# A hybrid backbone on eight cores: low weight parts on VectorE alone, modulation products dealt out anew, q copies moved ahead

## The chip, the cores and the metric

The kernel runs on one Trainium2 chip, as one program on its 8 cores. The metric is the device time of the slowest core in microseconds. Three runs of the kernel before took 724.49, 724.79 and 725.54 us, so the median is 724.79. No data passes between the cores; each computes the columns of the latent grid that it owns, with the neighbours that it needs for them.

## The reference

There are 512 latent tokens (an 8 x 64 grid), 256 context tokens, model width 1024, and two layers. Layer 0 mixes by a gated convolution, layer 1 by neighbourhood attention (16 heads) over a window of the grid and all context keys. Each layer ends with a squared-ReLU MLP of width 4096. All inputs and weights are float32.

```
for layer i:
    sh1, sc1, gt1, sh2, sc2, gt2 = split(silu(c) @ ada_w[i] + ada_b[i])      # the same for c_ctx
    h = rmsnorm(x, norm1_g[i]) * (1 + sc1) + sh1
    layer 0: b, g, v = split(h @ w_in);  y = (b * conv3(g * v)) @ w_out
    layer 1: q, k, v = split(h @ w_qkv); y = softmax(q k / 8 + bias, window and context) v @ w_out
    x = x + gt1 * y
    h = rmsnorm(x, norm2_g[i]) * (1 + sc2) + sh2
    x = x + gt2 * (relu(h @ w1)**2 @ w2)
out = rmsnorm(x, final_g)
```

The context tokens pass through the same weights in layer 0, and in layer 1 they give keys and values only.

## The kernel before

**Units.** The weights come as 192 units of 128 x 1024 float32 (512 KB), each loaded by one DMA that SyncE issues. In order: 24 units of the convolution's input (U_CONV_IN; three to a tile of 128 channels: c gate, v, b gate), 8 of its output (U_CONV_OUT = 24), 64 of the first MLP (U_MLP0 = 32; four chunks, each a first half of 8 units of w1 and a second half of 8 units of w2), 8 of the values (U_V = 96), 8 of the queries (U_Q = 104), 8 of the keys (U_K = 112), 8 of the attention's output, and 64 of the second MLP. The loop `for ev in EVENTS` (L877 for TensorE, L1079 for ScalarE, L1464 for VectorE) runs a list written by `schedule()` (L186), the same on each engine; an engine waits by semaphores only.

**Three passes.** Up to the values, and for the keys, a product is made in three passes with operands in fp32r: weight and activation are each split in a high part (rounded) and a low part (the rest), and high x high, low x high and high x low are added in PSUM (`narrow_units`, L749; L760 are its matmuls, 24 to a unit). For the weights ScalarE makes w_hi by a copy (`split_hi`, L920) and then w_lo = raw - w_hi is made. Units 0 to 3 and 24 to 103 have w_lo from VectorE. In units 4 to 23 GpSimd makes 320 of the 1024 columns and VectorE 704, in the key units GpSimd 384 and VectorE 640 (`split_columns`, L130; L572 and L1149). There are four slots for split weights (SPLITS) and the splits are made three units ahead (AHEAD), so w_hi of a unit waits until TensorE is through with the unit four before. A raw place is loaded anew when its w_lo is done. The queries, the attention's output and the second MLP need no split (`wide_unit`, L794).

**The start.** In the first four units TensorE goes through START_STEPS (L73) while the eight tiles of the first norm are made one after another, each by a step of `first_norm` (ScalarE L962, VectorE L1205). The first 16 columns of 128 of the modulation come from TensorE (`terms`, L637, and `sums`, L648); their weights (ada_pe) are loaded among the first units.

**Modulation products.** The other 80 columns of 128 (tiles) are summed on VectorE: one instruction a tile and condition (c and, for the first 48, c_ctx) multiplies the tile by a row of silu values and sums (`ada_product`, L1153, L1163). That makes 128 products. Tiles come by SyncE's DMAs into five slots (`ada_load`, L524); a load waits until the slot's products are done. `ada_per_unit` (L160) says how many products VectorE makes in each unit, after its split and before its residual; ADA_START products lie in the first norm, at its steps 5, 6 and 7. When the eight tiles of a group are there, `ada_group` (L1171) adds the bias. SyncE's list goes by units too: at unit u first the weight loads whose place is free by then, then the tiles for the products up to u and five more.

**The MLP.** In a first half each unit ends with VectorE's product by the inverse norm (L1268), ScalarE's relu and two squares (L1007, L1010 g_hi, L1011), and GpSimd's g_lo (L594). The second half's units read all eight tiles of g in turn, so their first unit waits for the last g_hi and g_lo, and end with a residual on VectorE (L1311).

**Values and queries.** Eight value units are turned tile by tile on TensorE (`v_turn`, L787) and copied back by ScalarE and VectorE in turns. The last four turns stand among the query units, one behind each. The queries' two halves are summed in PSUM, copied with the scale by ScalarE (QS, L1054) and brought into place by eight small matmuls (`q_sum`, L805), in banks 6 and 7 of PSUM, from which VectorE copies them (L1396). The first q sum stands behind the fifth query unit and its turn, the second behind the first key unit.

Of the kernel before, what the change touches and what calls it, by code (L numbers as in the profile page):

```python
# [141 lines left out]
LO_DVE = [u for u in SPLIT_UNITS if split_columns(u) < D]

# [12 lines left out]
ADA_START = 4  # L156
# [3 lines left out]
def ada_per_unit(u):  # L160

    if u < FIRST or U_CONV_OUT - 3 <= u < U_CONV_OUT:
        return 1 if u < U_CONV_OUT - 1 else 0
# [4 lines left out]
    if u < U_MLP0 + KT:
        return 2
    if u < U_V - KT:  # L170
        return 2 if u % 3 == 0 else 1
    return 0
# [49 lines left out]
def bank_plan():  # L222
# [14 lines left out]
    for ev in EVENTS:  # L237
# [32 lines left out]
        elif what == "q_sum":  # L270
            use(("q_sum", ev[1]), "dve", 6 + ev[1])
# [20 lines left out]
def build(nc, wts, adas, xh, xk, params, consts, rpb, out):  # L292
# [97 lines left out]
    with ExitStack() as es:  # L390
# [15 lines left out]
        hi_done, lo_pool, lo_done, units_done = sems("hi_done lo_pool lo_done units_done")  # L406
# [33 lines left out]
        def wait_split(engine, u):  # L440

            if u in LO_POOL:
                engine.wait_ge(lo_pool, LO_POOL.index(u) + 1)
            if u in LO_DVE:
                engine.wait_ge(lo_done, LO_DVE.index(u) + 1)
# [116 lines left out]
        def _(pool):  # L562
# [5 lines left out]
            def split_lo(u):  # L568
                if u not in LO_POOL:
                    return  # L570
                pool.wait_ge(hi_done, SPLIT_UNITS.index(u) + 1)
                pool.tensor_tensor(*lo_parts(u, 0, split_columns(u))).then_inc(lo_pool, 1)  # L572
# [42 lines left out]
        def _(pe):  # L615
# [7 lines left out]
            def start():  # L623
# [293 lines left out]
        def _(act):  # L917
# [112 lines left out]
            def unit(u):  # L1030
                split_hi(u + FIRST if u < FIRST else split_next(u))
# [18 lines left out]
                elif u < U_K:  # L1050
                    half, kq = divmod(u - U_Q, 4)
                    if kq == 3:
                        act.wait_ge(units_done, u + 1)
                        act.activation(QS[:, half, :], bank(("q", half)), ACT.Copy, scale=ATTN_SCALE).then_inc(act_free, 1)  # L1054
# [612 lines left out]
```

## Time and profile before

| | |
|---|---|
| runs | 724.49, 724.79, 725.54 us |
| the profiled execution | 723.82 us, span of its slowest core 721.9 us |
| spans of the 8 cores | 719.7 to 721.9 us, granted TensorE clock 0.983 to 0.986 |
| TensorE | busy 700.3 us (97%), 3686 matmuls |
| VectorE | busy 464.4 us (64%); products L1163 181.1 us (128 at 1415 ns), w_lo L1149 128.0 us (105 at 1220 ns) |
| ScalarE | busy 271.1 us (38%); w_hi L930 1051 ns each, relu L1007 472 (two a unit), squares L1010 573 and L1011 556 |
| GpSimd | busy 98.8 us (14%); w_lo L572 30.2 us (21 at 1438 ns), g_lo L594 39.7 us (32 at 1239 ns) |
| VectorE, product by the inverse norm L1268 | 619 ns each |
| DMA | 156.6 MB, mean 217 GB/s |

Engines are PE (TensorE's matmuls), PEld (its weight loads), DVE (VectorE), ACT (ScalarE), POOL (GpSimd) and SPq (SyncE's queue of DMA issues). Times are microseconds from the span's start, on the slowest core. A line such as L760 is a line of the kernel. An entry in brackets says how long an engine was idle before an instruction and which event ended that. PEclk is the clock granted to TensorE as a share of 2.4 GHz, so 0.50 is its lower level, 1.2 GHz.

### The profile page before, as it was taken

The page shows a single profiled execution, that of the slowest core. Times are in us where ns is not written, and L with a number is a line of the kernel's source. Part 1 is how long each engine was busy: PE and PEld are TensorE (multiplying, and loading weights), DVE is VectorE, ACT ScalarE, POOL GpSimd, SP SyncE. Part 2 cuts the span into 40 slices and gives each one's busy share as a digit, 9 for nine tenths or more (in the row PEclk, how much of TensorE's full clock was granted, in tenths as well). Part 3 has the DMA queues.
Part 4 walks back from the last instruction along what each step waited for, and adds up shares of the span by engine and source line. Part 5 has one row for each costly group of instructions (what it writes and reads, how often), then busy time and mean ns, then how long its engine had stood idle before and what let it go on. Part 6 is the DMA issues. An engine that isn't in the chain of part 4 may idle for free.

```text
span 721.9 us, 9855 instructions; the slowest of 8 cores (719.7 to 721.9 us)
## 1 busy us (share of the span) xinstructions
PE 700.3 (97%) x3686; PEld 590.4 (82%) x3686; DVE 464.4 (64%) x770; ACT 271.1 (38%) x457; POOL 98.8 (14%) x82
## 2 busy tenths in 40 slices
PE   9689999999999799999999999999999999999996
PEld 5568999999999699999999999999999598754333
DVE  4558999999969987679766876676642444430002
ACT  5323332334535521553145423554423533322112
POOL 0001443413002200121002200220020311000000
PEclk9998999999999989999999999999999999999999
DMA  8997686868436774457558997854349864899970
GB/s 246 334 308 239 205 237 207 282 204 276 145 99 196 205 224 152 146 171 231 181 177 251 254 309 205 251 157 121 113 125 318 263 221 115 244 323 330 324 273 15
DMA packets 42958, 156.61 MB, mean 217 GB/s; under 512 B 4768, under 2 KB 5152, under 8 KB 42784
## 3 DMA queue, kind: packets, MB, share of 16 engines
q1 hardware_dynamic: 42768, 155.24, 69.6%
q0 software_dynamic: 144, 0.75, 0.4%
q8 instruction: 29, 0.48, 0.3%
q14 instruction: 17, 0.14, 0.1%
HBM read 155.71 MB, written 0.26 MB: 216 GB/s over the span
## 4 chain that ended last, share of the span: by engine, by line
PE 85%; DVE 6%; SPq 4%; DMA 3%; issue 1%; ACT 1%; POOL 0%; DVEq 0%; ACTq 0%
PE ps L760 63%; PE ps L799 9%; PE ps L781 5%; DVE ada_products L1163 3%; SPq L537 3%; DMA ada_tiles<-adas 3%; PE ps L805 2%; PE ps L670 1%; DVE w_lo L1149 1%; PE ps L873 1%; PE ps L857 1%; PE ps L701 1%; SPq L522 1%; PE ps L863 0%; ACT v_rows L1021 0%
## 5 line engine op out<-in xcount | busy, mean ns | idle before, releaser
L1163 DVE CUSTOM_DVE_ANT_0 ada_products<-ada_tiles,silu_rows 128x1024 f32<-128x1024 f32 x128 | 181.1, 1415 | 5.9 <-DMA ada_tiles<-adas 3.0
L760 PE MATMUL ps<-h_hi,w_hi 128*128 128x442 f32 (+1 forms) x480 | 175.4, 368 | 0.1
L760 PE MATMUL ps<-h_hi,w_lo 128*128 128x442 f32 (+1 forms) x480 | 174.3, 366 | 0.0
L760 PE MATMUL ps<-h_lo,w_hi 128*128 128x442 f32 (+1 forms) x480 | 173.9, 365 | 0.0
L930 ACT ACTIVATE w_hi<-raw_own 128x1024 fp32r<-128x1024 f32 x105 | 109.6, 1051 | 118.5 <-PE ps L760 108.8
L1149 DVE TENSOR_TENSOR w_lo<-raw_own,w_hi 128x1024 fp32r<-128x1024 f32 (+2 forms) x105 | 128.0, 1220 | 16.9 <-ACT w_hi L930 16.5
L760 PE MATMUL ps<-g_hi,w_hi 128*128 128x440 f32 x320 | 117.5, 367 | 2.9 <-ACT g_hi L1010 2.9
L760 PE MATMUL ps<-g_lo,w_hi 128*128 128x440 f32 x320 | 117.0, 366 | 1.7 <-POOL g_lo L594 1.7
L760 PE MATMUL ps<-g_hi,w_lo 128*128 128x440 f32 x320 | 117.1, 366 | 0.0
L760 PEld LDWEIGHTS ps<-h_hi,w_hi 128*128 128x128 f32 x480 | 90.3, 189 | 8.5 <-issue 1.5
L760 PEld LDWEIGHTS ps<-h_lo,w_hi 128*128 128x128 f32 x480 | 90.5, 189 | 7.2
L760 PEld LDWEIGHTS ps<-h_hi,w_lo 128*128 128x128 f32 x480 | 90.5, 188 | 7.0 <-issue 0.2
L594 POOL TENSOR_TENSOR g_lo<-relu,g_hi 128x440 fp32r<-128x440 f32 x32 | 39.7, 1239 | 265.2 <-ACT relu L1011 265.2
L760 PEld LDWEIGHTS ps<-g_hi,w_hi 128*128 128x128 f32 x320 | 61.0, 191 | 7.7 <-ACT g_hi L1010 3.5
L760 PEld LDWEIGHTS ps<-g_lo,w_hi 128*128 128x128 f32 x320 | 60.7, 190 | 7.0 <-POOL g_lo L594 2.7
L760 PEld LDWEIGHTS ps<-g_hi,w_lo 128*128 128x128 f32 x320 | 60.8, 190 | 3.9
L1007 ACT ACTIVATE relu<-scaled_by_inverse 128x184 f32<-128x184 f32 x64 | 27.2, 472 | 74.4 <-DVE scaled_by_inverse L1268 74.4
L1311 DVE SCALAR_TENSOR_TENSOR x_kept<-ps,ada,x_kept 128x184 f32<-128x184 f32 x80 | 32.1, 442 | 27.4 <-PE ps L760 26.3
L1268 DVE TENSOR_TENSOR scaled_by_inverse<-ps,inv_rows 128x442 f32<-128x442 f32 x32 | 19.8, 619 | 44.5 <-PE ps L760 42.9
L1407 DVE TENSOR_TENSOR normed_queries<-ps,ada 128x256 f32<-128x256 f32 x4 | 1.7, 424 | 70.2 <-PE ps L805 70.2
L572 POOL TENSOR_TENSOR w_lo<-raw_own,w_hi 128x320 fp32r<-128x320 f32 (+1 forms) x21 | 30.2, 1438 | 85.5 <-ACT w_hi L930 85.4
L1268 DVE TENSOR_TENSOR scaled_rows<-ps,inv_rows 128x442 f32<-128x442 f32 x16 | 9.7, 618 | 34.7 <-PE ps L760 27.1
(191 smaller groups left out, 684.2 us busy)
## 6 DMA issues: line engine op xcount, KB each, us to landing
raw_own<-wts SPq DMA_DIRECT2D x120, 512.0 KB, 5.5
ada_tiles<-adas SPq DMA_DIRECT2D x80, 512.0 KB, 4.9
ada_pe<-adas SPq DMA_DIRECT2D x16, 512.0 KB, 18.4
raw_w<-wts SPq DMA_DIRECT2D x14, 512.0 KB, 14.0
raw_h<-wts SPq DMA_DIRECT2D x14, 512.0 KB, 16.2
raw_ada<-wts SPq DMA_DIRECT2D x12, 512.0 KB, 9.0
raw_g<-wts SPq DMA_DIRECT2D x9, 512.0 KB, 13.6
raw_x<-wts SPq DMA_DIRECT2D x9, 512.0 KB, 17.0
```

Source lines behind the costliest of these rows:

```text
L537: sp.dma_start(ADP[j][:, :, :], adas[ADA_PE[j]].rearrange("p (k n) -> p k n", k=KT)).then_inc(adp_in[k], 16)
L572: pool.tensor_tensor(*lo_parts(u, 0, split_columns(u))).then_inc(lo_pool, 1)
L594: pool.tensor_tensor(GL[:, s, :], AA[:, s % 2, :], GH[:, s, :].bitcast(F32), ALU.subtract).then_inc(g_lo, 1)
L760: mm = pe.matmul(dst[:, 0:tok], narrow(split, u)[:, k, :], act_[:, k, 0:tok], start=(k == 0 and pass_ == 0), stop=(k == KT - 1 and pass_ = ...
L781: mm = pe.matmul(bank(("v", 4 * half + c))[:, 0:TOK + 2], wide(split, u)[:, kk, c * P:(c + 1) * P], h[:, k, 0:TOK + 2], start=(k == 0 and ...
L799: mm = pe.matmul(dst[kk * NQ:(kk + 1) * NQ, :], queries[:, k0 + kk, :], raw[:, kk, :], start=first, stop=last)
L930: act.activation(WH[:, u % SPLITS, :], RAWS[PLACE_OF[u][0]][:, :], ACT.Copy).then_inc(hi_done, 1)
L1007: ins = act.activation(RR[:, s % 2, a:b], RV[:, s % 2, a:b], ACT.Relu, bias=RV[:, s % 2, TOK + cond:TOK + cond + 1])
L1149: dve.tensor_tensor(*lo_parts(u, split_columns(u), D)).then_inc(lo_done, 1)
L1163: dve.tensor_tensor_reduce(JUNK[:, :], AR[:, n % ADA_SLOTS, :], CB[:, cond, :], 1.0, 0.0, ALU.mult, ALU.add, ACC[:, cond, tile:tile + 1]). ...
L1268: dve.tensor_tensor(dst, src[:, 0:TOK + 2], INV[:, :], ALU.mult).then_inc(dve_free, 1)
L1311: ins = dve.scalar_tensor_tensor(X[:, k, a:b], y[:, a:b], ADA[:, 0, cond, gate + k:gate + k + 1], X[:, k, a:b], ALU.mult, ALU.add)
```

## The change

1. All w_lo are made by VectorE, 1024 columns each; GpSimd's part and its semaphore go.
2. ADA_START goes from 4 to 2: product 0 is made at step 6 of the first norm and product 1 at step 7, units 0 to 3 make 1, 1, 2 and 2 products instead of 1 each, and SyncE issues one tile, not two, before it goes on with the weights.
3. In the first MLP a unit of a first half makes one product and one of a second half two; before, it was two in the first half of chunk 0, and then two in each third unit and one in the others, up to the last second half, which has none. Group 5 (the gate of the first MLP's residual) thus is complete only in the second half of chunk 0, and its bias is added column by column.
4. The last four v turns go behind the first key unit, so that five query units stand together; the q sums use banks 0 and 1; ScalarE makes a q copy ahead of the weight splits of that step, and two of these (key units 0 and 1) are made at the fourth query unit.
5. `warm_up` gets its bank as a parameter; the bank stays 7.

```diff
-LO_POOL = [u for u in SPLIT_UNITS if split_columns(u) > 0]
-LO_DVE = [u for u in SPLIT_UNITS if split_columns(u) < D]
...
-ADA_START = 4
+ADA_START = 2
...
-    if u < FIRST or U_CONV_OUT - 3 <= u < U_CONV_OUT:
+    if u < FIRST:
+        return (1, 1, 2, 2)[u]
+    if U_CONV_OUT - 3 <= u < U_CONV_OUT:
         return 1 if u < U_CONV_OUT - 1 else 0
...
-    if u < U_MLP0 + KT:
-        return 2
     if u < U_V - KT:
-        return 2 if u % 3 == 0 else 1
+        return 1 if (u - U_MLP0) % (2 * KT) < KT else 2
...
-    ev.append(("unit", U_Q))
-    for p in range(4, PAIRS):
-        ev += [("unit", U_Q + p - 3), ("v_turn", p)]
-    ev += [("q_sum", 0)] + [("unit", u) for u in range(U_Q + 5, U_K + 1)] + [("q_sum", 1)]
+    ev += [("unit", u) for u in range(U_Q, U_Q + 5)] + [("q_sum", 0)]
+    ev += [("unit", u) for u in range(U_Q + 5, U_K + 1)] + [("v_turn", p) for p in range(4, PAIRS)] + [("q_sum", 1)]
...
-            use(("q_sum", ev[1]), "dve", 6 + ev[1])
+            use(("q_sum", ev[1]), "dve", ev[1])
...
             for u in range(U_V):
-                if u + AHEAD >= FIRST:
-                    split_lo(u + AHEAD)
...
-            pool.wait_ge(ada_set, len(ADA_TILES) // KT)
+            pool.wait_ge(ada_set, len(ADA_TILES) // KT + KT - 1)
...
             def unit(u):
-                split_hi(u + FIRST if u < FIRST else split_next(u))
+                if U_Q <= u < U_K and (u - U_Q) % 4 == 3:
+                    half = (u - U_Q) // 4
+                    act.wait_ge(units_done, u + 1)
+                    act.activation(QS[:, half, :], bank(("q", half)), ACT.Copy, scale=ATTN_SCALE).then_inc(act_free, 1)
+                if not U_Q + 2 <= u <= U_Q + 3:
+                    split_hi(u + FIRST if u < FIRST else split_next(u))
+                if u == U_Q + 3:
+                    split_hi(split_next(u - 1))
+                    split_hi(split_next(u))
...
-                dve.tensor_tensor(*lo_parts(u, split_columns(u), D)).then_inc(lo_done, 1)
+                dve.tensor_tensor(*lo_parts(u)).then_inc(lo_done, 1)
...
-                    if tile >= 2 * KT and tile % KT == KT - 1:
-                        ada_group(tile // KT, ACC[:, :, tile - 7:tile + 1], ada_conds(tile))
+                    if tile // KT == 5:
+                        ada_group(tile, 1, ada_conds(tile))
+                    elif tile >= 2 * KT and tile % KT == KT - 1:
+                        ada_group(tile - 7, KT, ada_conds(tile))
...
-                    for op in {KT - 3: (0,), KT - 2: (1,), KT - 1: (2, 3)}.get(k, ()):
+                    for op in {KT - 2: (0,), KT - 1: (1,)}.get(k, ()):
                         ada_product(op)
...
-                        if u == U_MLP0 + KT:
+                        if i == 0:
                             dve.wait_ge(ada_set, groups_done[0])
```

## Rows read from the trace of the kernel before

**Rows 1.** TensorE's waits over the run: total us, times, longest

```profile
PE ps L760 <- ACT g_hi L1010: 2.9, 1, 2.9
```

**Rows 2.** The chain that ended last: start us, us, what

```profile
30.72 18.17 DMA ada_tiles<-adas
...
63.03 140.28 PE ps L760 x684
...
252.57 267.89 PE ps L760 x1321
```

**Rows 3.** TensorE's timeline at the start: start us, us, operation [idle before]

```profile
27.62 1.08 PE L644 MATMUL ps<-ada_pe,silu_c 128*32 128x128 f32 x32 [1.15 <-DMA ada_pe<-adas]
...
46.62 0.50 PE L653 MATMUL ps<-pick,ada_parts 128*128 128x2 f32 x4
...
48.61 1.08 PE L644 MATMUL ps<-ada_pe,silu_c 128*32 128x128 f32 x32
52.24 0.67 PE L670 MATMUL ps<-h_hi,w_hi 128*128 128x456 f32 x2 [2.55 <-ACT h_hi L973]
```

**Rows 4.** VectorE's timeline at the start

```profile
43.23 0.17 DVE L1214 TENSOR_TENSOR ada<-ps,params 128x4 f32<-128x4 f32 x1 [1.13 <-PE ps L653]
...
45.19 0.82 DVE L1230 SCALAR_TENSOR_TENSOR h_lo<-normed,ada,h_hi 128x200 fp32r<-128x200 f32 x2 [0.58 <-ACT h_hi L973]
49.03 1.23 DVE L1163 CUSTOM_DVE_ANT_0 ada_products<-ada_tiles,silu_rows 128x1024 f32<-128x1024 f32 x1 [3.02 <-DMA ada_tiles<-adas]
```

**Rows 5.** Windows of 2 us: length, busy by engine, PEclk, DMA share, GB/s

```profile
54.00:56.00 2.00, 2.00 (x9) 1.85 (x8) 1.11 (x6) 0.17 (x1) 0.00 (x0) 0.50 0.98 322
...
254.00:256.00 2.00, 2.00 (x7) 1.81 (x6) 2.00 (x2) 0.46 (x1) 0.00 (x0) 0.50 0.71 145
```

**Rows 6.** Modulation tile 2: its issue, then KB and us to landing

```profile
42.12 0.70 SPq L531 DMA_DIRECT2D ada_tiles<-adas  x1
...
ada_tiles<-adas SPq DMA_DIRECT2D x1, 512.0 KB, 19.1
```

**Rows 7.** VectorE's timeline in the convolution

```profile
88.57 0.35 DVE L1277 TENSOR_TENSOR conv_u<-ps,conv_c 128x200 f32<-128x200 f32 x1
...
89.41 0.87 DVE L1149 TENSOR_TENSOR w_lo<-raw_own,w_hi 128x704 fp32r<-128x704 f32 x1
...
96.07 1.42 DVE L1293 SCALAR_TENSOR_TENSOR conv_y<-conv_u,params,conv_y 128x457 f32<-128x457 f32 x2
...
98.13 0.88 DVE L1149 TENSOR_TENSOR w_lo<-raw_own,w_hi 128x704 fp32r<-128x704 f32 x1
...
103.09 0.37 DVE L1277 TENSOR_TENSOR conv_u<-ps,conv_c 128x200 f32<-128x200 f32 x1
```

**Rows 8.** VectorE's timeline in chunk 0 of the MLP

```profile
212.87 0.62 DVE L1268 TENSOR_TENSOR scaled_by_inverse<-ps,inv_rows 128x442 f32<-128x442 f32 x1 [5.50 <-PE ps L760]
213.40 1.22 DVE L1149 TENSOR_TENSOR w_lo<-raw_own,w_hi 128x1024 fp32r<-128x1024 f32 x1
214.53 1.22 DVE L1163 CUSTOM_DVE_ANT_0 ada_products<-ada_tiles,silu_rows 128x1024 f32<-128x1024 f32 x1
...
215.79 2.05 DVE L1163 CUSTOM_DVE_ANT_0 ada_products<-ada_tiles,silu_rows 128x1024 f32<-128x1024 f32 x1
...
248.65 0.62 DVE L1268 TENSOR_TENSOR scaled_by_inverse<-ps,inv_rows 128x442 f32<-128x442 f32 x1
...
260.13 0.80 DVE L1311 SCALAR_TENSOR_TENSOR x_kept<-ps,ada,x_kept 128x184 f32<-128x184 f32 x2 [0.97 <-PE ps L760]
261.28 1.23 DVE L1149 TENSOR_TENSOR w_lo<-raw_own,w_hi 128x1024 fp32r<-128x1024 f32 x1 [0.35 <-ACT w_hi L930]
```

**Rows 9.** TensorE's timeline around the queries

```profile
563.22 1.94 PE L799 MATMUL ps<-raw_own,h_q 128*64 128x512 f32 x8
...
571.16 1.10 PE L805 MATMUL ps<-consts,q_halves 128*128 128x64 f32 x8 [0.65 <-DVE v L1502]
...
580.66 0.45 PE L760 MATMUL ps<-h_hi,w_hi 128*128 128x442 f32 x1
```

More of the change, by code:

```diff
@@ L404, in build @@
         w_in = [sem(f"w_in_{kind}{n}") for kind, n in PLACES]
-        hi_done, lo_pool, lo_done, units_done = sems("hi_done lo_pool lo_done units_done")
+        hi_done, lo_done, units_done = sems("hi_done lo_done units_done")
         act_free, dve_free = sems("act_free dve_free")
@@ L440, in wait_split @@
         def wait_split(engine, u):
[L442 to L445, printed above, removed]
+            engine.wait_ge(lo_done, SPLIT_UNITS.index(u) + 1)
         def wait_landed(engine, u):
@@ L450, in wait_landed, with lo_parts @@
             engine.wait_ge(w_in[place], 16 * (USES[place].index(u) + 1))
-        def lo_parts(u, a, b):
-            return (WL[:, u % SPLITS, a:b], RAWS[PLACE_OF[u][0]][:, a:b], WH[:, u % SPLITS, a:b].bitcast(F32),
-                    ALU.subtract)
+        def lo_parts(u):
+            return WL[:, u % SPLITS, :], RAWS[PLACE_OF[u][0]][:, :], WH[:, u % SPLITS, :].bitcast(F32), ALU.subtract
         def split_next(u):
@@ L565, in _ @@
             pool.memset(CSI[:, :, :], 0.0).then_inc(ones_set, 1)
[L568 to L572, printed above, removed]
             for u in range(U_V):
-                if u + AHEAD >= FIRST:
-                    split_lo(u + AHEAD)
                 if u == U_CONV_OUT + 1:
@@ L627, in start @@
                 claim(("inv", 0))
-                warm_up(4)
+                warm_up(4, 7)
                 pe.wait_ge(ones_set, 3)
@@ L658, in start @@
                     silu_rows(b)
-                warm_up(4)
+                warm_up(4, 7)
                 mean_squares(0)
@@ L690, in start, with warm_up @@
                         products(k, WL, HH, us)
-            def warm_up(times):
+            def warm_up(times, b):
                 for _ in range(times):
-                    pe.matmul(PS[:, 7, :], ONES[:, :], free(ONES[:, 0:1], [[0, 4], [1, P]]), start=True, stop=True,
+                    pe.matmul(PS[:, b, :], ONES[:, :], free(ONES[:, 0:1], [[0, 4], [1, P]]), start=True, stop=True,
                               skip_group_check=True)
@@ L1050, in unit @@
                 elif u < U_K:
[L1051 to L1054, printed above, removed]
+                    pass
                 elif u < U_OUT:
@@ L1145, in split_lo @@
             def split_lo(u):
-                if u not in LO_DVE:
+                if u is None:
                     return
                 dve.wait_ge(hi_done, SPLIT_UNITS.index(u) + 1)
-                dve.tensor_tensor(*lo_parts(u, split_columns(u), D)).then_inc(lo_done, 1)
+                dve.tensor_tensor(*lo_parts(u)).then_inc(lo_done, 1)
             groups_done = [0]
@@ L1167, in ada_product, with ada_group @@
                     dve.engine_nop().then_inc(ada_used, 1)
-                    if tile >= 2 * KT and tile % KT == KT - 1:
-                        ada_group(tile // KT, ACC[:, :, tile - 7:tile + 1], ada_conds(tile))
-            def ada_group(group, src, conds):
-                layer, col = divmod(group * KT, 48)
+                    if tile // KT == 5:
+                        ada_group(tile, 1, ada_conds(tile))
+                    elif tile >= 2 * KT and tile % KT == KT - 1:
+                        ada_group(tile - 7, KT, ada_conds(tile))
+            def ada_group(tile, count, conds):
+                layer, col = divmod(tile, 48)
                 for cond in conds:
-                    ins = dve.tensor_tensor(ADA[:, layer, cond, col:col + KT], src[:, cond, :],
-                                            PAR[:, PC_AB + group * KT:PC_AB + (group + 1) * KT], ALU.add)
+                    ins = dve.tensor_tensor(ADA[:, layer, cond, col:col + count], ACC[:, cond, tile:tile + count],
+                                            PAR[:, PC_AB + tile:PC_AB + tile + count], ALU.add)
                 ins.then_inc(ada_set, 1)
```

10 lines of the change are left out of this document (removed).

## The prediction

> **What bounds the kernel now.** The busy line says TensorE 97%, so I looked for the few places where TensorE does nothing, and then at what held it there. First view, the waits of TensorE: beside the arrival of the first tables (which the change leaves alone) two stand out, 2.6 us for the normalised input at L670 [rows 3] and 2.9 us for g_hi at L760 [rows 1]. Second view, the chain of waits: it leaves TensorE for a modulation tile that lands at 30.72 + 18.17 = 48.9 us and releases VectorE's first product; afterwards it is almost all L760, at 140.28 / 684 = 0.2051 us a matmul in the convolution (24 to a unit: 4.92 us) and 267.89 / 1321 = 0.2028 in the MLP (4.87 us) [rows 2]. So a microsecond counts only where TensorE idles or waits its turn, and VectorE matters where it is the one that holds it. Third view, the timelines there.
>
> Place A, the start. TensorE ends its modulation matmuls at 48.61 + 1.08 = 49.69 and starts the next at 52.24 [rows 3]. VectorE could have gone on at 45.19 + 0.82 = 46.01, but its next instruction is product 0, which waits 3.02 us for its tile [rows 4]. After that gap the granted clock is 0.50, its 1.2 GHz level [rows 5]; after a gap of 1.15 us it was not (32 small matmuls took 1.08 us, as at 48.61) [rows 3].
>
> Place B, the join between the halves of MLP chunk 0. VectorE's round per unit there is (248.65 - 212.87) / 7 = 5.11 us, above TensorE's 4.87, since it makes two products a unit and GpSimd's g_lo stretches the second from 1.22 to 2.05 [rows 8]. TensorE finishes unit 33 at 212.87; eight units further (41) would be 212.87 + 8 x 4.87 = 251.8, and it is 260.13 [rows 8]. The join costs 8.3 us: some 6 of waiting, the rest unit 41 at a granted clock of 0.50 [rows 5].
>
> Place C, the queries: from 563.22 to 580.66 [rows 9] eight query units, four turns, two q sums and one key unit, with a wait of 0.65 us for VectorE's copy [rows 9] and switches between kinds of matmul.
>
> **The change part by part.** All is worked against the profiled execution (723.82 us; span 721.9). The median of the runs is 724.79, 0.97 us more, and that is added at the end.
>
> *1. Product 0 goes behind step 6 of the first norm, product 1 behind step 7.* A step takes VectorE from 43.23 to 46.01, 2.78 us, and h_hi is made just before h_lo begins, 45.19 - 43.23 = 1.96 us in [rows 4]. Step 6 can begin when TensorE's sums of step 6 are out, 46.62 + 0.50 = 47.1 [rows 3]; h_hi is there at 49.1, before TensorE is through at 49.69. So the gap of 2.55 us goes, and the slow clock with it. What is late next: step 7. Product 0 (tile landed at 48.9) takes VectorE from 49.9 to 51.1, step 7's h_lo is done at 51.1 + 2.78 = 53.9, and TensorE, having done some ten matmuls since 50.9, waits about 0.5 us for it at 53.4. From 49.69 there are 32 matmuls of 0.2051, the sums at 0.4 and this wait: 49.69 + 6.6 + 0.4 + 0.5 = 57.2 instead of 63.03 [rows 2]. Gain 5.8 us, if the fourth unit's low part is there: w_hi of unit 4 waits for unit 0 (about 54.4), so w_lo ends at 54.5 + 1.05 (w_hi, the page's costliest groups) + 1.2 = 56.7. It is.
>
> *2. One tile less is loaded ahead of the weights (ADA_START).* Transfers land in order of issue. Tile 1 now stands behind the loads of units 5 to 9, just ahead of tile 2. Tile 2 was issued at 42.12 and landed 19.1 later, at 61.2 [rows 6]; from tile 0 (48.9) to it are seven landings, 1.76 us each. So tile 1 lands at 61.2 - 1.76 = 59.5. VectorE wants it behind w_lo of unit 4, at 56.7, and stands 2.8 us. Queued behind it on VectorE: the gating of unit 1, w_lo of unit 5 and all that follows; TensorE waits for these. From 59.5: product 1.26, gating 0.84, w_lo 1.13 [rows 7, 8]: w_lo of unit 5 is ready at 62.9, and TensorE is through unit 4 at 57.2 + 4.9 = 62.1. It waits 0.9. Until w_lo of unit 8 VectorE then has seven products (8.8), w_lo 6, 7 and 8 (3.4), gating 2 and 4 (2.06 + 0.84) and one g_lo in the way (0.8): 62.9 + 15.9 = 78.8, about 79 with the semaphores; TensorE is there at 63.0 + 3 x 4.92 = 77.8 and waits 1.3. Cost 2.2 us, so 5.8 - 2.2 = 3.6 remain. These waits I hold too short for the clock, by the gap of 1.15 us [rows 3]. Bounds: 0 (all eaten) to 5.8.
>
> *3. Low parts of units 4 to 23 and of the key units all on VectorE.* A unit's w_lo goes from 704 columns (0.87 busy at 89.41 [rows 7], 0.80 to the next instruction) to 1024 (1.13). A triple of units asks of VectorE 3 x 1.13 + 5 x 1.26 + 0.84 + 2.06 (96.07 to 98.13) [rows 7, 8] + 0.8 for one g_lo that stretches a product (2.05 against 1.22 [rows 8]) = 13.4 us. Before it was 103.09 - 88.57 = 14.5 [rows 7], since GpSimd's three subtractions stretched what ran beside them. TensorE takes 3 x 4.92 = 14.8. So past unit 8 VectorE gains 1.4 us a triple on TensorE, and more waits shouldn't come. The Trainium skill ("SBUF — State Buffer", the terms and the section "Who interferes with whom") says that of the engines only VectorE and GpSimd contend, through one port pair, and the loser is blocked for the other's whole instruction; the trace has a milder price, 0.83 us for a g_lo, where the rule would take its full 1.24. By the rule a triple would be 0.4 us longer, and tile 1's delay would cost 2.6 instead of 2.2. In the key stage VectorE has over 2 us of idle time a unit, which hides 0.33.
>
> *4. One product in units of the MLP's first halves, two in the second.* First half: 0.53 + 1.13 + 1.26, a g_lo at 0.8 and on odd units the small adds at 0.3: 4.0 of 4.87. VectorE waits for TensorE, so the lag of place B isn't built up; unit 39's g_lo follows TensorE by 0.62 + 2 x 0.47 + 0.57 + 0.56 + 1.24 = 3.9 us (VectorE, four times ScalarE, GpSimd, by the page's means), and TensorE wants it after 7/8 of a unit, 4.3, and at its third pass, 4.6. Second half: w_lo starts when ScalarE has made w_hi, 261.28 - 260.13 = 1.15 us behind TensorE [rows 8]; with 1.15 for it, two products at 1.26 and 0.1 the residual stands 4.9 us behind, with the single-column adds 5.1, against TensorE's 4.87. But each unit's w_lo waits for TensorE anew, so the lag doesn't add up and stays near 0.3. Nobody waits for it: w_lo is needed two units later. The gain is the 8.3 us of place B; bounds 5.5 (the slow clock comes back through another wait) and 8.3.
>
> *5. Queries.* From 563.22 (1.94 for two units' matmuls [rows 9]; 0.88 a unit behind one another, as eight of them in 7.02 in the chain's last part): five units 4.4, q sum 0.84, three units 2.65, key unit 4.9, four turns 1.8, q sum 0.84, switches 0.2: 563.22 + 15.6 = 578.8 against 580.66. The first q copy (ScalarE) is needed at 567.6; it can begin at 563.22 + 4 x 0.88 = 566.7, about when ScalarE is through its turn copies, and takes 0.6. The first key unit's low part is ready 1.05 + 1.2 behind it, at 569.6, and needed at 571.2. Gain 1.9 us; bounds 0.6 (the one wait) and 2.9.
>
> Sum: 3.6 + 8.3 + 1.9 = 13.8. 723.82 - 13.8 = 710.0; at the median 711.0. All bounds at their poor end: 724.79 - 6.1 = 718.7; at their good end 724.79 - 17.0 = 707.8.
>
> **Rivals.**
> *R1, VectorE keeps the start's gain:* tile 1 lands later than 59.5, or a triple costs the old 14.5, so that nothing is caught up and the 3.6 is lost: 714.6. For it: 2.8 us of standing at the worst place. Against: the triple's sum.
> *R2, the clock falls after the two short waits:* each like unit 41, which took 260.13 - 252.57 = 7.6 us [rows 2, 8] for 4.9, so 2.7 each and 5.4 in all: 716.4. Against: the 1.15 us gap. The Trainium skill ("TensorE: Matmul & The Clock Gate", part 1) has the clock fall after idle time and come back only after steady work, which both drops bear out [rows 5]; by it one of these waits could fall wrong, and that is why R2 stands here.
> *R3, transfers become the bound in the third chunk:* tiles there serve one product, so two a unit and a weight are 24 x 512 KB in eight units, 12.6 MB in 39 us = 323 GB/s; the queue moved 322 when its share was 0.98 [rows 5]. At a tenth less it is 4.3 us late, if the five tile slots don't cover it: 715.3.
> *R4, slower: what stretches VectorE isn't GpSimd.* If products and low parts in the convolution stay as long as the stretched one (2.05 for 1.22), a triple is 3 x 1.9 + 5 x 2.16 + 2.9 = 19.4, and 6.7 triples are (19.4 - 14.8) x 6.7 = 31 us late: 711.0 + 31 = 742. It turns the sign from a triple of 14.8 + 13.8 / 6.7 = 16.9 on. Against: at 214.53 the product is 1.22 while ScalarE and transfers work [rows 8].
>
> **How the numbers follow.** Forecast 72%, R1 10%, R2 7%, R3 6%, R4 3%, and 2% that gains and losses cancel. The forecast's own range is 708 to 714; to hold R1, R2 and most of R3 I take 707 to 717. A measurement tells 0.2% (1.4 us) from no change. Forecast and R1 to R3 are all faster by more: 94% with some allowance, same 2%, slower 4%.
>
> **What would show it.** Right: TensorE's wait for h_hi at L670 under 1 us and a granted clock of 1.00 from 50 to 60; VectorE standing some 2.8 us for a modulation tile near 57; TensorE waiting for w_lo near 62 and 78, about 2 us together; conv_u at L1277 every 13.4 us until VectorE has caught up; no wait for g_hi in the first chunk, and full clock there; the second key unit 15.6 us behind the first query unit. Wrong: TensorE waiting for w_lo in each triple (R1, R4), a clock of 0.50 between 60 and 85 (R2), VectorE waiting for tiles in chunk 2 (R3), or two products in a second half that delay the next first half.

## The result, and the profile after

The changed kernel takes 712.29 us (median; 711.93 to 712.75) against 724.79 before: 12.5 us less. The ratio is 0.9826, 95% interval 0.9807 to 0.9845. The forecast was 711.0. (In some comparisons below two or more cores were held back in part of the runs, by some 12 us or more, so times there are of the undisturbed runs; where e9, e10 and e11 ran, the granted clock lay near 0.9 for every kernel, the one before too, at 760.95 us, and only what lies ahead of the clock's fall to 0.81, at 58.8 us or later, is read.)

The page of the profiled execution (712.75 us; span 710.0 on core 3; the other cores 707.8 to 709.1):

```profile
PE 696.6 (98%) x3686; PEld 589.8 (83%) x3686; DVE 456.5 (64%) x784; ACT 271.4 (38%) x457; POOL 62.2 (9%) x54
...
L1136 DVE CUSTOM_DVE_ANT_0 ada_products<-ada_tiles,silu_rows 128x1024 f32<-128x1024 f32 x128 | 165.9, 1296 | 4.4 <-DVE ada_sums L1136 1.9
...
L1122 DVE TENSOR_TENSOR w_lo<-raw_own,w_hi 128x1024 fp32r<-128x1024 f32 x105 | 130.4, 1244 | 10.6 <-ACT w_hi L898 10.2
```

VectorE took over all of GpSimd's subtractions (its w_lo rise from 128.0 to 130.4 us), and yet it is busy 8 us less, since a product now lasts 1296 ns on the mean instead of 1415. TensorE's waits over the run (the longest eight of core 3; total us, times, longest):

```profile
PE ps L612 <- DMA ada_pe<-adas: 3.5, 2, 3.0
PE ps L677 <- DVE square_sums L1169: 1.4, 1, 1.4
PE ps L663 <- POOL epsilon L542: 1.0, 1, 1.0
PE ps L705 <- DVE squares_queries L1406: 1.0, 1, 1.0
PE ps L773 <- ACT sums L1048: 0.8, 1, 0.8
PE ps L831 <- DVE probs L1367: 0.6, 1, 0.6
PE ps L728 <- DVE w_lo L1122: 0.3, 1, 0.3
PE ps L638 <- DVE h_lo L1205: 0.3, 1, 0.3
```

The wait of [rows 1] for g_hi is gone, and so is the one for h_hi of [rows 3]. The chain shows the same (start, us, what):

```profile
28.93 1.93 PE ps L612 x32
...
81.02 120.45 PE ps L728 x588
...
206.32 303.89 PE ps L728 x1512
```

The last line answers to [rows 2]: the whole MLP is one unbroken piece, where it was broken at 252.57. The first line will matter below: 32 small matmuls in 1.93 us, where 1.08 is their time at full clock [rows 3].

To see where the 11.9 us of span went I cut each core's TensorE timeline at the same instructions. Start: to the last modulation matmuls (`terms(7)`). A: from there to unit 4, the rest of the first norm. B: to the mean squares of the first MLP, that is the convolution. C: to the mean squares after it, the first MLP. V: values. Q: first query unit to first scores. R: the rest.

| stage | before, 8 cores | after, 8 cores | core 4 before (slowest) | core 3 after (slowest) | difference |
|---|---|---|---|---|---|
| start | 48.6 to 50.4 | 48.0 to 52.0 | 48.61 | 51.95 | +3.34 |
| A | 11.3 to 14.4 | 8.73 to 8.76 | 14.42 | 8.75 | -5.67 |
| B | 140.10 to 140.15 | 140.05 to 142.33 | 140.12 | 140.60 | +0.48 |
| C | 318.9 to 320.1 | 311.14 to 311.15 | 319.54 | 311.15 | -8.39 |
| V | 40.53 | 40.53 | 40.53 | 40.53 | 0 |
| Q | 22.37 to 22.39 | 20.71 to 20.73 | 22.38 | 20.73 | -1.65 |
| R | 136.3 to 136.5 | 136.3 to 136.8 | 136.3 | 136.3 | 0 |

Three stages are shorter, B gives a little back, and the slowest core after the change is one that had a slow start, in a stretch that the change leaves alone.

*Stage A.* Core 0 comes to `terms(7)` at the time of core 4 before, so its timeline answers to [rows 3]:

```profile
48.62 1.08 PE L612 MATMUL ps<-ada_pe,silu_c 128*32 128x128 f32 x32
49.63 0.68 PE L638 MATMUL ps<-h_hi,w_hi 128*128 128x456 f32 x2
...
53.94 0.48 PE L638 MATMUL ps<-h_lo,w_hi 128*128 128x456 f32 x1 [0.30 <-DVE h_lo L1205]
...
57.38 0.37 PE L728 MATMUL ps<-h_hi,w_hi 128*128 128x456 f32 x1
```

TensorE goes on at once, waits 0.30 us for h_lo, and starts unit 4 at 57.38. The windows that answer to [rows 5] (core 3) are at full clock in both places (the column before the last two is PEclk):

```profile
54.00:56.00 2.00, 2.00 (x14) 1.85 (x13) 1.64 (x6) 0.54 (x2) 0.00 (x0) 1.00 1.01 322
...
254.00:256.00 2.00, 2.00 (x12) 1.88 (x11) 1.97 (x4) 1.06 (x1) 0.00 (x0) 1.00 0.83 258
```

*Stage B.* VectorE of core 3 in the convolution, which answers to [rows 7], with one g_lo of GpSimd:

```profile
61.46 1.23 DVE L1136 CUSTOM_DVE_ANT_0 ada_products<-ada_tiles,silu_rows 128x1024 f32<-128x1024 f32 x1 [1.02 <-DMA ada_tiles<-adas]
...
62.61 0.36 DVE L1252 TENSOR_TENSOR conv_u<-ps,conv_c 128x200 f32<-128x200 f32 x1
...
72.35 1.43 POOL L559 TENSOR_TENSOR g_lo<-conv_g,g_hi 128x440 fp32r<-128x440 f32 x1 [71.13 <-ACT g_hi L949]
72.72 2.15 DVE L1136 CUSTOM_DVE_ANT_0 ada_products<-ada_tiles,silu_rows 128x1024 f32<-128x1024 f32 x1
...
76.26 0.37 DVE L1252 TENSOR_TENSOR conv_u<-ps,conv_c 128x200 f32<-128x200 f32 x1
...
79.65 1.22 DVE L1122 TENSOR_TENSOR w_lo<-raw_own,w_hi 128x1024 fp32r<-128x1024 f32 x1
...
143.11 0.36 DVE L1252 TENSOR_TENSOR conv_u<-ps,conv_c 128x200 f32<-128x200 f32 x1
```

It stands for tile 1 first; then six triples take 143.11 - 62.61 = 80.5 us, 13.42 each. One product in each is stretched to 2.15, the one beside GpSimd's g_lo; low parts stay at 1.22. Core 1 starts unit 4 at 56.76, earliest of all, and pays most; its TensorE waits twice:

```profile
62.57 0.44 PE L728 MATMUL ps<-h_hi,w_hi 128*128 128x456 f32 x1 [0.71 <-DVE w_lo L1122]
...
78.79 0.45 PE L728 MATMUL ps<-h_hi,w_hi 128*128 128x456 f32 x1 [1.11 <-DVE w_lo L1122]
```

*Stage C.* In a first half VectorE is now ahead, and waits for TensorE (core 3; answers to [rows 8]):

```profile
211.02 0.62 DVE L1243 TENSOR_TENSOR scaled_by_inverse<-ps,inv_rows 128x442 f32<-128x442 f32 x1 [5.50 <-PE ps L728]
...
230.59 0.62 DVE L1243 TENSOR_TENSOR scaled_by_inverse<-ps,inv_rows 128x442 f32<-128x442 f32 x1 [1.94 <-PE ps L728]
235.44 0.62 DVE L1243 TENSOR_TENSOR scaled_by_inverse<-ps,inv_rows 128x442 f32<-128x442 f32 x1 [0.88 <-PE ps L728]
```

*Stage Q.* TensorE of core 3 (answers to [rows 9]): from the first query unit to the second key unit 568.79 - 552.98 = 15.8 us, 17.4 before.

```profile
552.98 1.94 PE L767 MATMUL ps<-raw_own,h_q 128*64 128x512 f32 x8
...
557.54 1.08 PE L773 MATMUL ps<-consts,q_halves 128*128 128x64 f32 x8
...
566.23 1.91 PE L759 MATMUL ps<-consts,v_rows 128*110 128x128 f32 x16
...
568.79 0.45 PE L728 MATMUL ps<-h_hi,w_hi 128*128 128x442 f32 x1
```

### The profile page after: what moved, and what is told of

Its sections match the earlier page's. It is cut to its first block, busy times and chain, and to the rows that moved or that the text cites. A ratio compares the mean times of both kernels' runs of the same rounds, so it can differ in the third digit from the quotient of the medians.

```text
span 710.0 us, 9813 instructions; the slowest of 8 cores (707.8 to 710.0 us)
## 1 busy us (share of the span) xinstructions
PE 696.6 (98%) x3686; PEld 589.8 (83%) x3686; DVE 456.5 (64%) x784; ACT 271.4 (38%) x457; POOL 62.2 (9%) x54
## 4 chain that ended last, share of the span: by engine, by line
PE 89%; DMA 5%; DVE 3%; SPq 1%; issue 1%; ACT 0%; DVEq 0%; ACTq 0%
PE ps L728 66%; PE ps L767 10%; PE ps L749 5%; DMA ada_pe<-adas 3%; DMA ada_tiles<-adas 3%; PE ps L773 2%; DVE ada_products L1136 1%; PE ps L841 1%; PE ps L825 1%; PE ps L638 1%; DVE w_lo L1122 1%; PE ps L669 1%; SPq L515 1%; PE ps L759 0%; PE ps L831 0%
## 5 line engine op out<-in xcount | busy, mean ns | idle before, releaser
L1136 DVE CUSTOM_DVE_ANT_0 ada_products<-ada_tiles,silu_rows 128x1024 f32<-128x1024 f32 x128 | 165.9, 1296 | 4.4 <-DVE ada_sums L1136 1.9
L1122 DVE TENSOR_TENSOR w_lo<-raw_own,w_hi 128x1024 fp32r<-128x1024 f32 x105 | 130.4, 1244 | 10.6 <-ACT w_hi L898 10.2
L1286 DVE SCALAR_TENSOR_TENSOR x_kept<-ps,ada,x_kept 128x184 f32<-128x184 f32 x80 | 32.1, 442 | 15.2 <-PE ps L728 12.9
L559 POOL TENSOR_TENSOR g_lo<-conv_g,g_hi 128x440 fp32r<-128x440 f32 x8 | 11.3, 1413 | 151.0 <-ACT g_hi L949 151.0
```

Source lines behind the costliest of these rows:

```text
L559: pool.tensor_tensor(GL[:, t, :], GF[:, t % 2, :], GH[:, t, :].bitcast(F32), ALU.subtract).then_inc(g_lo, 1)
L1122: dve.tensor_tensor(*lo_parts(u)).then_inc(lo_done, 1)
L1136: dve.tensor_tensor_reduce(JUNK[:, :], AR[:, n % ADA_SLOTS, :], CB[:, cond, :], 1.0, 0.0, ALU.mult, ALU.add, ACC[:, cond, tile:tile + 1]). ...
L1286: ins = dve.scalar_tensor_tensor(X[:, k, a:b], y[:, a:b], ADA[:, 0, cond, gate + k:gate + k + 1], X[:, k, a:b], ALU.mult, ALU.add)
```

## The experiments

**One part at a time.** Each of the first four kernels is the kernel before with one part of the change, all on one chip (before there: 722.94).

*e1: the dealing of products in the first MLP, with the bias column by column, and nothing else (the core of the edit).*

```diff
-    if u < U_MLP0 + KT:
-        return 2
     if u < U_V - KT:
-        return 2 if u % 3 == 0 else 1
+        return 1 if (u - U_MLP0) % (2 * KT) < KT else 2
...
```

> The kernel before, with the dealing of the products inside the first MLP alone (one a unit in first halves, two in second halves). Stages by TensorE's timeline on each core: S1 up to its last modulation matmuls, S2 from there to unit 4, S3 from unit 4 to the mean squares of norm 1, S4 to those of norm 2, S6 from the first query unit to the first scores. Theory T (separate places): the join of chunk 0 is cured by this part alone, S4 falls from 318.9-320.1 to 311.1-311.2 on every core, S2, S3 and S6 stay at 11.3-14.4, 140.1 and 22.4; total 716.5. Theory R (relief): what made room is that GpSimd's subtractions no longer stretch VectorE's work, so that it comes to the MLP early; then this part alone leaves a wait at the join, S4 above 315 and the total above 720.

Measured: 714.9 us, ratio 0.988 (0.9855 to 0.9906). C is 311.15 on each core, V and Q are as before, B too but for one core (140.60), A is 10.5 to 14.8 (11.3 to 14.4 in the profile of before), and the clock at the join of chunk 0 stays up (core 5):

```profile
254.00:256.00 2.00, 2.00 (x12) 1.87 (x11) 1.92 (x7) 0.00 (x0) 0.00 (x0) 1.00 0.69 246
```

So the dealing alone is worth the 8.4 us of C, two thirds of the gain, and needs none of the other parts.

*e2: the start alone (ADA_START 2, products at steps 6 and 7, 1, 1, 2, 2); GpSimd keeps its shares.*

```diff
-ADA_START = 4
+ADA_START = 2
...
-                    for op in {KT - 3: (0,), KT - 2: (1,), KT - 1: (2, 3)}.get(k, ()):
+                    for op in {KT - 2: (0,), KT - 1: (1,)}.get(k, ()):
...
```

> The kernel before, with the start alone (products 0 and 1 behind steps 6 and 7, 1, 1, 2, 2 in units 0 to 3, one tile ahead of the weights); GpSimd still makes 320 columns of w_lo in units 4 to 23. T: S2 falls to 8.7 on every core, and S3 rises from 140.1 to 141.5-143.5, because VectorE waits for tile 1 and its triple of 14.5 us catches up only 0.3 us a triple on TensorE's 14.8; S4 stays at 319-320; total 722.5 to 724. R: VectorE falls behind with each triple, TensorE waits for w_lo over and over, S3 above 145 and the total at or above 725.

Measured: 724.08 us, ratio 1.0011 (0.9998 to 1.0024): no gain. A is 9.0 on every core (8.7 expected), but B is 142.9 to 144.1. A and B together are 152.2 us on the mean of the cores. With the old start they are 152.3 in the profile of the kernel before, and 151.8, 150.8 and 151.5 in those of e1, e3 and e4, since A differs from one execution to the next. So what the start gains is all given back in the convolution. B lies above the 143.5 that T allowed on two cores (143.7 and 144.1), and the time just above T's 724; the bounds of R (145 and 725) are not reached.

*e3: the queries alone.*

```diff
-    for p in range(4, PAIRS):
-        ev += [("unit", U_Q + p - 3), ("v_turn", p)]
-    ev += [("q_sum", 0)] + [("unit", u) for u in range(U_Q + 5, U_K + 1)] + [("q_sum", 1)]
+    ev += [("unit", u) for u in range(U_Q, U_Q + 5)] + [("q_sum", 0)]
+    ev += [("unit", u) for u in range(U_Q + 5, U_K + 1)] + [("v_turn", p) for p in range(4, PAIRS)] + [("q_sum", 1)]
...
```

> The kernel before, with the order of the queries, q copies and turns alone; GpSimd still makes 384 columns of w_lo of the key units. T: S6 falls from 22.4 to 20.7 on every core, nothing else moves; total 723.1. R: the first key unit's low part, shared with GpSimd, comes too late for the early key unit, S6 stays above 21.5, total above 724.

Measured: 721.77 us, ratio 0.9981 (0.9965 to 0.9997). Q is 20.70 to 20.73 instead of 22.38, and B, C and V are as before. A is 9.3 to 11.3, though nothing was changed there: two cores happen not to wait for h_hi, and the others wait 1.5 us at most.

*e4: all low parts on VectorE, alone (`split_columns` returns 0).*

> The kernel before, with all low parts on VectorE alone. T: no change of the time (724 to 725.5): in S3 TensorE is the bound with and without it (140.1), and in chunk 0 no low part was GpSimd's; only VectorE's triple in the convolution falls from 14.5 to about 13.4 us. R: this part carries the gain, total at or below 721.

Measured: 723.35 us, ratio 1.0002 (0.9989 to 1.0015). B is 140.05 to 140.13; Q is 0.28 longer. With the late start VectorE is not late in the convolution, and what it gains there shortens nothing.

**Parts against each other.** The next four are the changed kernel with one thing altered (before there: 722.68).

*e5: GpSimd gets its shares back.*

```diff
-    return 0
+    if u < FIRST:
+        return 0
+    if u < U_CONV_OUT:
+        return 320
+    if u < U_Q:
+        return 0
+    return 384
...
```

> The changed kernel, with the low parts split between VectorE and GpSimd again (320 columns in units 4 to 23, 384 in the key units). T: VectorE's triple is 14.5 us again, so the lag from tile 1 isn't caught up and TensorE waits for w_lo at more units than 5 and 8: S3 from 140.0-142.3 to 142-145, S2, S4 and S6 as changed (8.7, 311.2, 20.7); total 713.5 to 716. R: without the relief the joins wait again, S4 above 313, total above 718. If moving the low parts is worth nothing: total 712.3, S3 140-142.3.

Measured: 714.26 us (712.89 to 715.3), ratio 0.9875 (0.985 to 0.9899). B is 142.9 to 144.2, A 9.0, C and Q as in the changed kernel. VectorE's triples (core 4):

```profile
73.91 0.37 DVE L1282 TENSOR_TENSOR conv_u<-ps,conv_c 128x200 f32<-128x200 f32 x1
...
144.41 0.35 DVE L1282 TENSOR_TENSOR conv_u<-ps,conv_c 128x200 f32<-128x200 f32 x1
```

Five triples in 70.5 us, 14.1 each; in the changed kernel the same five take 143.11 - 76.26, 13.4 each. At 14.1 VectorE does not catch up by the end of the convolution: TensorE of every core stands some 0.45 us for a g_lo near 164 and 0.7 to 1.1 us ahead of the first MLP units near 199, where the changed kernel has no wait. A and B together are 152.4 us on the mean, 150.0 in the changed kernel. So the low parts are worth 2.4 us once the early start is there; alone (e4) they move nothing, and the early start without them (e2) gains nothing.

*e6: fewer products beside the units at the start (one in units 0 to 3, two more at the convolution's end).*

```diff
     if u < FIRST:
-        return (1, 1, 2, 2)[u]
+        return 1
     if U_CONV_OUT - 3 <= u < U_CONV_OUT:
-        return 1 if u < U_CONV_OUT - 1 else 0
+        return 2 if u < U_CONV_OUT - 1 else 0
```

> The changed kernel, with one product in each of units 0 to 3 and the two that this leaves made in units 21 and 22. Theory P (too many products before w_lo of unit 8): the wait for w_lo at unit 8 (0.3 to 1.1 us by core) goes, that at unit 5 (0.7 on the core with the earliest start) stays; S3 140.1 to 140.9; total 711.3 to 712. Theory L (the late landing of tile 1 alone): both waits stay, total 712.3.

Measured: 712.38 and 712.26 us undisturbed; ratio 0.9897 (0.9792 to 1.0001), too wide to tell anything. No core waits more than 0.1 us for w_lo near 62 or 79, so the wait at unit 5, which P expected to stay, goes too. But B is 140.1 to 141.3, mostly 140.8. The loss lies at one place: on seven of the eight cores TensorE stands 0.5 to 0.7 us ahead of the first MLP units (core 0):

```profile
195.29 0.18 DVE L1231 TENSOR_TENSOR h_lo<-ada,h_hi 128x16 fp32r<-128x16 f32 x1
...
195.57 0.64 PE L728 MATMUL ps<-h_hi,w_hi 128*128 128x442 f32 x2 [0.72 <-issue]
```

The trace names no releaser there, but in the code these units wait for the shift columns (`cols_set`, L855), and the instruction that ends them (L1231) is done 0.1 us ahead. In the changed kernel it is done some 0.3 us ahead and TensorE does not stand. So the two products are made so late that VectorE brings these columns too late.

*e7: tile 1 is issued ahead of unit 5's weights, as before the change; products as in the change.*

```diff
-            for n in range(ADA_START // 2):
+            for n in range(2):
...
-            units, tiles = FIRST + 1, ADA_START // 2
+            units, tiles = FIRST + 1, 2
```

> The changed kernel, with tile 1 loaded ahead of unit 5's weights again; the products stay where the change put them. L: VectorE's wait for tile 1 (1.0 to 2.7 us by core) goes, and with it the waits for w_lo at units 5 and 8; S3 140.1 on every core; total 711.3 to 712. P: the wait at unit 8 stays above 0.7 us, total 712.3. A loss is possible too: the weights of units 5 to 9 land 1.7 us later each; if one of them is then late, TensorE waits for it near 60 and the total is above 712.5.

Measured: 711.02 and 711.47 us undisturbed; ratio 0.9879 (0.9781 to 0.9978), too wide to tell it from the changed kernel. B is 140.03 to 140.06 on every core, whatever its start. On core 1 the product that waited 2.69 us for its tile in the changed kernel now follows w_lo at once:

```profile
56.20 1.22 DVE L1122 TENSOR_TENSOR w_lo<-raw_own,w_hi 128x1024 fp32r<-128x1024 f32 x1 [0.67 <-ACT w_hi L898]
57.34 1.22 DVE L1136 CUSTOM_DVE_ANT_0 ada_products<-ada_tiles,silu_rows 128x1024 f32<-128x1024 f32 x1
```

All that B gives back in the changed kernel goes back to this one tile's landing, then. (e6 shows that fewer products behind the tile would also have kept its delay from TensorE.) A and B are 148.8 together on the mean; the four profiles with the old start have 150.8 to 152.3.

*e8: the modulation's first tables take turns with the first weights.*

```diff
-START_LOADS = [("pair", 0), ("unit", 0), ("unit", 1), ("pair", 1), ("unit", 2), ("pair", 2), ("unit", 3)]
-START_LOADS += [("pair", k) for k in range(3, KT)]
+START_LOADS = [("pair", 0), ("unit", 0), ("pair", 1), ("unit", 1), ("pair", 2), ("unit", 2), ("pair", 3), ("unit", 3)]
+START_LOADS += [("pair", k) for k in range(4, KT)]
```

> The changed kernel, with the first loads in the order tables 0, unit 0, tables 1, unit 1, tables 2, unit 2, tables 3, unit 3 (before: tables 0, units 0 and 1, tables 1, unit 2, tables 2, unit 3, tables 3). TensorE waits 2.6 to 4.3 us for tables 1 near 22 us on every core. Theory E (early tables): they land a transfer earlier, 1.6 us, S1 falls from 48.0-52.0 to 46.5-50.5, S2 stays 8.7, S3 rises by 0.5 to 1 as tile 1 lands where it did; total 711.3 to 712. Theory F (the transfers bound all of S1): S1 and total unchanged, 712.3.

Measured: 710.12, 710.3 and 710.92 us undisturbed; ratio 0.9824 (0.9796 to 0.9853). The start is 47.3 to 49.6, B 140.25 to 142.44: by and large, the earlier a core starts, the more it gives back for tile 1. The ratio is that of the changed kernel, since the kernel before was faster on this chip too (722.13 to 724.29).

**Both edits, and the cause of stage A.** e9 is e7 and e8 in one, e10 puts product 0 back behind step 5, e11 is the changed kernel itself.

> The changed kernel with both edits of the two experiments before it: the tables of the modulation take turns with the first units' weights, and two modulation tiles, not one, are issued ahead of unit 5's weights. L (the start's loss in the convolution comes from the landing of tile 1) and E (the other part of the loss is a late landing of the tables): the last modulation matmuls at 47.3 to 49.6 us, the first norm's end to unit 4 in 8.7, from unit 4 to the first mean squares 140.05 on every core, no wait for w_lo; 709 to 710 us, 2.5 below the changed kernel (ratio to the kernel before about 0.980). Rival F (the early start is bounded by the weights as a whole, so that whatever starts earlier waits later): 140.05 becomes 141 or more again, and the time is that of the better of the two, 710.3 to 711.

```diff
-                    for op in {KT - 2: (0,), KT - 1: (1,)}.get(k, ()):
+                    for op in {KT - 3: (0,), KT - 1: (1,)}.get(k, ()):
```

> The changed kernel with product 0 back behind step 5 of the first norm, where the kernel before has it. T (product 0 ahead of h_lo of step 6 held TensorE, and the granted clock fell after the gap): TensorE waits 1.5 to 2.6 us for h_hi at L638 on the cores whose tile lands late; where the gap is above 2 us the clock is 0.50 behind it and the way to unit 4 takes 11 to 14.4 us, elsewhere 9.5 to 11; the stage from unit 4 is then the shorter again (140.1 to 141); 713 to 716 us. Rival U (the gap and the clock at the start came from something else that the change altered, such as the tables' landing or GpSimd's subtractions): the way to unit 4 stays at 8.7 to 9.3 us and the time at 712.3.

> The changed kernel itself once more, for a comparison on the same chip: 712.3 us (711.9 to 712.8), ratio to the kernel before 0.983; from unit 4 to the first mean squares 140.0 to 142.3, the longer the earlier a core starts.

From these only the start and A can be read. In e9 and e11 the start is 47.2 to 50.5 and 47.4 to 50.2, and A is 8.7 on all cores. e10 brings the wait for h_hi back on seven of eight cores, in the main longer the earlier a core starts, and so shows how A depends on it. TensorE's timeline, from cores 1, 7 and 4 in this order:

```profile
51.39 0.65 PE L638 MATMUL ps<-h_hi,w_hi 128*128 128x456 f32 x2 [1.11 <-ACT h_hi L941]
...
51.03 0.66 PE L638 MATMUL ps<-h_hi,w_hi 128*128 128x456 f32 x2 [1.66 <-ACT h_hi L941]
...
52.34 1.10 PE L638 MATMUL ps<-h_hi,w_hi 128*128 128x456 f32 x2 [3.22 <-ACT h_hi L941]
```

A is 8.74 without a wait (core 0), then 9.73, 9.98, 10.16 and 10.29 with waits of 0.57, 0.82, 1.00 and 1.11, then 11.82, 11.97 and 14.38 with 1.66, 1.78 and 3.22. Up to 1.11 us A is 9.2 and the wait; from 1.66 on there is more. The windows from 54 to 56 of the same three cores:

```profile
54.00:56.00 2.00, 1.76 (x9) 1.27 (x7) 1.42 (x5) 0.90 (x2) 0.00 (x0) 1.00 0.99 291
...
54.00:56.00 2.00, 2.00 (x6) 1.74 (x6) 1.42 (x4) 0.79 (x2) 0.00 (x0) 0.50 1.07 238
...
54.00:56.00 2.00, 2.00 (x8) 1.84 (x7) 0.91 (x4) 0.06 (x1) 0.00 (x0) 0.50 0.99 289
```

The granted clock stays at 1.00 on core 1 and is at its 1.2 GHz level on the other two. Product 0 ahead of step 6 is thus the cause of the long stage A before: a wait, and behind the longer waits the slow clock. In the profile of the kernel before, the clock falls on four cores (waits of 1.99 to 2.55 us) and stays at 1.00 on the other four (1.48 to 1.80), whose A is 9.8 and the wait; core 1 of these:

```profile
51.84 0.66 PE L670 MATMUL ps<-h_hi,w_hi 128*128 128x456 f32 x2 [1.80 <-ACT h_hi L973]
...
54.00:56.00 2.00, 2.00 (x11) 1.68 (x9) 1.29 (x4) 0.90 (x2) 0.00 (x0) 1.00 1.03 324
```

*e12: e9's kernel once more.*

> The kernel with both edits once more, on a chip that grants the full clock after the start. L and E: last modulation matmuls at 47.2 to 50.5 us, 8.7 to unit 4, 140.05 from unit 4 to the first mean squares on every core, no wait for w_lo; 709 to 710.5 us. F: that stage 141 us or more on the cores that start early, and 710.3 to 711.

Measured: 711.17 and 712.25 us undisturbed, beside 722.16, 723.07 and 723.41 of before on that chip. B is 140.03 to 140.06 on all cores, and the chain of its slowest core shows the convolution in one piece from unit 4 on:

```profile
60.66 140.03 PE ps L728 x684
```

So L holds, and F falls with it. E is not borne out: the start is 47.7 to 51.8 us, no shorter at its worst than with the old order, and the total stays above the 709 to 710.5 expected. Seven of the eight cores are done at 708.1 or earlier (five at 705.3 to 707.3); core 6, with the start of 51.77, sets the time at 709.4. The mean start, 49.4, is that of the profiles with the old order. The kernel with both edits was thus not shown to be faster than the changed one.

**What makes the start long.** The windows of the changed kernel at the start, of core 3 (start 51.95):

```profile
20.00:22.00 2.00, 0.40 (x2) 0.32 (x2) 1.21 (x4) 0.89 (x3) 0.00 (x0) 0.50 1.08 330
...
28.00:30.00 2.00, 1.41 (x23) 1.11 (x25) 1.38 (x5) 1.29 (x3) 0.00 (x0) 0.50 1.01 328
...
32.00:34.00 2.00, 2.00 (x8) 1.85 (x8) 0.47 (x3) 0.00 (x0) 0.00 (x0) 0.50 1.08 322
```

and of core 0 (start 48.62):

```profile
24.00:26.00 2.00, 2.00 (x16) 1.47 (x9) 0.00 (x0) 0.39 (x1) 0.00 (x0) 0.50 1.00 334
26.00:28.00 2.00, 1.87 (x38) 1.54 (x37) 1.17 (x4) 0.32 (x1) 0.00 (x0) 0.92 1.06 346
```

Core 3 is at the lower level in every window from 18 to 34, core 0 for some 3.4 us. Over all cores of the eleven profiles with the old order of loads, the 15 cores that spent some 3.4 us there reach `terms(7)` at 48.3 on the mean, the 12 with 6.8 us at 48.9, the 47 with about 10 us at 49.5, the 14 with 13.6 or more at 51.0. This is a connection, not a cause shown: TensorE also waits 2.4 to 5.4 us (1.4 on one core) for the second table at 21 to 24 us, and what is late can delay and slow at once. In the three profiles with e8's order that wait is 2.8 us at most; the mean start over 24 cores is 48.7 instead of 49.4, the longest of a profile 49.6, 50.5 and 51.8 against 49.9 to 52.6. What would keep the clock up there was not tried.

## Why the prediction came out

1. *Start gain, 5.8 (57.2 instead of 63.03).* The mechanism held: no wait for h_hi, the clock at 1.00, a wait of 0.30 for h_lo (0.5 forecast), unit 4 at 57.38 on the core that starts as core 4 did. What was mis-sized is the step from one core to the program. 5.8 was the gain of the core with the longest stage A (14.42); the other seven had 11.3 to 12.9, and against the 8.7 after the change that is 2.5 to 4.1. That 14.42 was itself a draw: with the same start, the longest A of an execution is 14.8 in e1, 11.3 in e3 and 12.8 in e4. And the slowest core after the change is another, whose start is 3.34 longer.
2. *Tile 1, 2.2.* It landed at 59.2 to 61.5 (59.5 forecast), VectorE stood 1.0 to 2.7 us on seven cores (2.8 forecast), and core 1 waited 0.71 and 1.11 (0.9 and 1.3 forecast), which made its B 2.2 longer. On the later cores it cost 0 to 1.6, on the slowest 0.48: there TensorE reaches unit 4 3.9 us later than on core 1, and the tile lands only 2.3 us later. e7 shows this tile to be all of it.
   Steps 1 and 2 together: 3.6 forecast, and 5.67 - 0.48 - 3.34 = 1.85 between the two slowest cores. This term carries nearly the whole error; core 3's late start goes with its slow clock from 18 to 34 us, and the prediction had read one core's start and had no term for its spread. On the mean of the cores A and B are 2.35 shorter than in the profile of the kernel before, but 0.8 to 1.9 shorter than in e1, e3 and e4. Luck has a part in the 1.85 as well: the slowest core reaches the end of B at 203.15 before and 201.30 after the change, but with the old start it is there at 202.99 in e1, 201.19 in e3 and 201.64 in e4. The medians of the runs leave 12.5 - 8.4 - 1.65 = 2.4 for steps 1 to 3.
3. *A triple, 13.4 against 14.5.* 13.42 measured. The 14.5 was one triple; over five it is 14.1, so VectorE gains 0.7 and not 1.1 a triple from the change. The price of a g_lo was set at 0.8; it is 0.93 (2.15 against 1.22). Neither is a price of the g_lo as such: it is what is left of the g_lo when VectorE's instruction is issued. The g_lo beside the stretched product of [rows 8] is this:

```profile
215.51 1.25 POOL L594 TENSOR_TENSOR g_lo<-relu,g_hi 128x440 fp32r<-128x440 f32 x1 [34.45 <-ACT relu L1011]
```

   The product was issued 0.28 us into it, at 215.79, and ends 217.84 - 216.76 = 1.08 us behind it. After the change the product at 72.72 is issued 0.37 us into its g_lo and ends 74.87 - 73.78 = 1.09 us behind it. So in both the product has its own time only once GpSimd is through. The rule of the Trainium skill ("SBUF — State Buffer", the section "Who interferes with whom"), an exclusive lock on which the loser is blocked, agrees with these rows. The prediction took it to be harder than the trace, because it set the whole g_lo against the product and not the part that was left.
4. *The join of chunk 0, 8.3.* 8.39, and e1 gives it by itself.
5. *Queries, 1.9.* 1.65; the way took 15.8 instead of 15.6.

The sum was 13.8; the spans differ by 1.85 + 8.39 + 1.65 = 11.9, the medians by 12.5. Of the rivals, R1 is what happens where the low parts stay divided (e2, e5: all of the start's gain gone on the mean), but not in the change as a whole; R2 did not occur, as the clock was at 1.00 behind core 1's waits of 0.71 and 1.11, R3 did not (VectorE waited 1.7 us for tiles over the run, 1.0 of it for tile 1), and R4 fell with the unstretched low parts at 1.22.

## What to carry to other kernels

Before pricing the removal of a wait, read the same stage on every core, and in more than one execution: the slowest core's wait is the largest of eight draws, and the time after is set by another core's draw. An edit that moves nothing alone (e4, ratio 1.0002) can be worth 2.4 us beside another that gains nothing alone (e2, 1.0011), so parts are best tried both alone and taken out of the whole. When a step is moved earlier, look at what its transfers stand behind now; here the order of two loads was worth up to 2.3 us on a core.

## What the runs showed of the hardware

Five profiles have product 0 ahead of step 6 (before, e1, e3, e4, e10), 40 cores in all, four of them without a wait for h_hi. The 21 that waited 0.57 to 1.53 us stayed at 2.4 GHz behind it, and the ten that waited 1.99 to 3.22 us fell to 1.2 GHz. Of the five between, four fell (1.66, 1.66, 1.78 and 1.80 us) and one did not (1.80, core 1 of the kernel before), so the length of the wait alone does not decide there. The longest in e10, 3.22 us, cost 14.38 - 8.74 = 5.64 us in all. On all 40 the clock is back at 1.00 by 60 us, with TensorE at work. That the clock falls with idle time and returns under steady work is what the Trainium skill ("TensorE: Matmul & The Clock Gate", part 1) says, and these rows agree. VectorE and GpSimd held each other up one whole instruction at a time. Over all cores of both kernels, the 304 products and low parts that VectorE issued during a g_lo ended 1.08 to 1.17 us behind it (288 of them 1.08 or 1.09), and the 640 g_lo, each issued during such an instruction of VectorE, ended 0.97 to 1.04 us behind that. Unexpected was how much the cores of one execution differ: they spent between 3.4 and 17 us at the lower level in the first 48 us, under the same program, and the start differed by up to 4.2 us (48.42 to 52.63 in e2).
